# Mixer pass with the output projection one tile behind, and the second norm moved to the MLP pass

### What is the reference?

```python
mod = jax.nn.silu(c) @ w_ada[l] + b_ada[l]
sh1, sc1, g1, sh2, sc2, g2 = jnp.split(mod, N_MOD, axis=-1)
h = layer_norm(x) * (1.0 + sc1[:, None]) + sh1[:, None]
proj = h @ w_in[l]                                   # 1024 -> 3584
a_val, a_gate, u_pool, gate_a, gate_b = jnp.split(proj, [...], axis=-1)
ya = a_val * jax.nn.sigmoid(a_gate)
ya = causal_dwconv(ya, w_dw_a[l], b_dw_a[l])         # 31 taps, 512 channels
ya = jax.nn.silu(layer_norm(ya, ln_a_g[l], ln_a_b[l]))
ya = ya @ w_pw_a[l]
pooled = causal_multiscale_pool(u_pool)              # windows 2, 4, 8, 16
yb = jnp.einsum("bsgc,gcd->bsgd", pooled, w_pool[l]).reshape(bsz, s, D_MODEL) * pool_scale[l]
merged = jax.nn.sigmoid(gate_a) * ya + jax.nn.sigmoid(gate_b) * yb
mix = merged @ w_out[l]
x = layer_norm(ALPHA * x + g1[:, None] * mix, ln1_g[l], ln1_b[l])
h = layer_norm(x) * (1.0 + sc2[:, None]) + sh2[:, None]
up = causal_dwconv(h @ w_up[l], w_dw_f[l], b_dw_f[l])   # 1024 -> 2 x 2816
v, gt = jnp.split(up, 2, axis=-1)
f = (jax.nn.gelu(gt) * v) @ w_down[l]
x = layer_norm(ALPHA * x + g2[:, None] * f, ln2_g[l], ln2_b[l])
```

### What was edited?

In the mixer pass the output projection of a tile now runs inside the next tile, between its convolution and its third gate; the first two gates move ahead of the convolution. The input has two hT buffers, and the rows of the tile ahead are normalised and transposed in the middle of a tile. The channel sums are added up by VectorE first (`presum`), so each tile has one pair of fp32 matmuls instead of four. The second norm of tile 0 is done in the last tile of the mixer pass, with TensorE's transposes, as the ninth of the transposes ahead. Of the other tiles only its statistics are taken in the mixer pass; in the MLP pass rows of x1 are loaded again, normalised by ScalarE, stored row by row and read back through DMAs that transpose. The weights of g1 are applied in tile 1 instead of tile 0 (`fold`). Of 33 parts of the MLP weights, 21 are cast through DRAM, and 12 are loaded by casting DMAs straight from fp32 into SBUF.

```diff
+        def load_h2(it):
+
+            e.wait_ge(*t_u.at(it - 1, 43))
+            for h in range(2):
+                e.wait_ge(q_h2[h].sem, 32 * it)
+            for kc in range(KC):
+                e.dma_start(out=hT[0][:, kc, :], in_=h2_d[it * T:(it + 1) * T, kc * P:(kc + 1) * P],
+                            transpose=True).then_inc(q_hl.sem, 16)
...
-        def transposes2(it, banks):
-            for q, b in enumerate(banks):
-                pb = ps[:, b, :].bitcast(BF16)
-                e.wait_ge(*free[b])
-                for a in range(2):
-                    kc = 2 * q + a
-                    for s in range(NSUB):
-                        mm = e.transpose(pb[:, a * T + s * P:a * T + (s + 1) * P], xb[:, s, kc * P:(kc + 1) * P],
-                                         identb[:, :])
-                        if kc == 0:
-                            mm._wait_ge(*a_xn2.at(it, s))
-                mm.then_inc(t_tr2.sem, 1)
-                free[b] = a_h2.at(it, q // 2) if q % 2 == 0 else v_h2.at(it, q // 2)
...
-        def stats(it, c):
-            if c == 0:
-                for b in range(2):
-                    if b in free:
-                        e.wait_ge(*free[b])
-            e.matmul(ps[:, 0, :], lhsT=ones_f[:, :], rhs=yb[:, c, :], start=(c == 0), stop=(c == 3))._wait_ge(
-                *a_conv.at(it, 2 * c))
-            e.matmul(ps[:, 1, :], lhsT=ones_f[:, :], rhs=nrm[:, 2 + c % 2, :], start=(c == 0), stop=(c == 3))._wait_ge(
-                *a_conv.at(it, 2 * c + 1)).then_inc(t_stat.sem, 1)
-            if c == 3:
-                free[0] = v_z.at(it, 3)
-                free[1] = v_var.at(it, 0)
-
-        def gate(it, j, half=(0, 1)):
+        def stats(it):
+            for b in C:
+                e.wait_ge(*free[b])
+            e.matmul(ps[:, bank_mean, :], lhsT=ones_f[:, :], rhs=nrm[0], start=True, stop=True)._wait_ge(*v_sum.at(it, 4))
+            e.matmul(ps[:, bank_sq, :], lhsT=ones_f[:, :], rhs=nrm[2], start=True, stop=True)._wait_ge(
+                *v_sum.at(it, 5)).then_inc(t_stat.sem, 1)
+            free[bank_mean] = v_z.at(it, 3)
+            free[bank_sq] = v_var.at(it, 0)
...
+        def mix_out(it, s):
+
+            for h in range(2):
+                b = pair_o(it, s)[h]
+                for kc in range(KC):
+                    if s == 0 and h == 0:
+                        e.wait_ge(*p_merge.at(it, kc))
+                        if it == 0:
+                            e.wait_ge(*v_fold.at(0, kc))
+                    mm = e.matmul(ps[:, b, :], lhsT=mg[:, kc, s * P:(s + 1) * P],
+                                  rhs=wout[:, kc, h * 512:(h + 1) * 512], start=(kc == 0), stop=(kc == KC - 1))
+                    if kc == 0:
+                        into(mm, b)
+                mm.then_inc(t_o.sem, 1)
+                free[b] = v_res.at(it, 2 * s + h)
...
+            if it == 1:
+                mod_rows(2, ada_a, C)
+            gate(it, 0)
+            gate(it, 1)
             if it == 0:
                 e.wait_ge(*v_wt.at(0, 3))
             for c in range(4):
                 conv(it, c, conv_bank[c])
-                if c > 0:
-                    stats(it, c - 1)
-            if it == 0:
-                mod_rows(2, ada_a, A)
-            gate(it, 0, (0,))
-            stats(it, 3)
-            gate(it, 0, (1,))
-            gate(it, 1)
+            transposes(it + 1)
+            if it > 0:
+                mix_out(it - 1, 0)
+                mix_out(it - 1, 1)
+            stats(it)
+            if it > 0:
+                mix_out(it - 1, 2)
+                mix_out(it - 1, 3)
             gate(it, 2)
...
             branches(it, 2)
-            if it > 0:
-                transposes2(it - 1, banks_tr2)
             gate(it, 4)
...
+            if 1 <= it <= 6:
+                mod_quad(it - 1)
             branches(it, 6)
             branches(it, 7)
-            if it < last:
-                transposes(it + 1)
-            for s in range(NSUB):
-                for h in range(2):
-                    b = out_pair[s][h]
-                    for kc in range(KC):
-                        if s == 0 and h == 0:
-                            e.wait_ge(*p_merge.at(it, kc))
-                            if it == 0:
-                                e.wait_ge(*v_fold.at(0, kc))
-                        mm = e.matmul(ps[:, b, :], lhsT=mg[:, kc, s * P:(s + 1) * P],
-                                      rhs=wout[:, kc, h * 512:(h + 1) * 512], start=(kc == 0), stop=(kc == KC - 1))
-                        if kc == 0:
-                            into(mm, b)
-                    mm.then_inc(t_o.sem, 1)
-                    free[b] = v_res.at(it, 2 * s + h)
 
 
         for it in range(nt):
             for n in range(NFF):
-                if it == 0 and n == 14:
-                    transposes2(last, banks_tr2_last)
+                if it == 0 and n == 2:
+                    for s in range(NSUB):
...
         def normalise2(it, s):
-            if s == 0 and it < last:
-                e.wait_ge(*t_tr.at(it + 1, 3))
-            e.activation(out=xb[:, s, :], in_=xr[k_res(it, s) % NXR][:, :], func=AF.Identity, scale=rs2[:, s:s + 1],
-                         bias=nb2[:, s:s + 1])._wait_ge(*v_ln2.at(it, 12)).then_inc(a_xn2.sem, 1)
+            r = it * NSUB + s
+            k = (4 if s % 2 == 0 else 3) * (it - 1) + s // 2
+            e.wait_ge(q_xs[s % 2].sem, 16 * (k + 1))
+            if s < 2 and it > 1:
+                e.wait_ge(q_out[2].sem, 16 * (it - 1))
+            if s >= 2:
+                e.wait_ge(q_h2[s % 2].sem, 32 * (it - 1) + 16)
+            e.activation(out=xn2[:, s % 2, :], in_=xs[s % 2][:, :], func=AF.Identity, scale=rs2[:, r:r + 1],
+                         bias=mv2[:, r, 0:1])._wait_ge(*v_nb2.at(0 if it < last - 1 else 1, 0)).then_inc(a_xn2.sem, 1)
 
...
+        def presum(it, c):
+
+            e.wait_ge(*a_conv.at(it, 2 * c + 1))
+            if c == 1:
+                e.tensor_tensor(out=nrm[0], in0=yb[:, 0, :], in1=yb[:, 1, :], op=ALU.add).then_inc(v_sum.sem, 1)
+                e.tensor_tensor(out=nrm[2], in0=nrm[2], in1=nrm[3], op=ALU.add).then_inc(v_sum.sem, 1)
+            else:
+                e.tensor_tensor(out=nrm[0], in0=nrm[0], in1=yb[:, c, :], op=ALU.add)._wait_ge(
+                    *v_sum.at(it, 2 * c - 4)).then_inc(v_sum.sem, 1)
+                e.tensor_tensor(out=nrm[2], in0=nrm[2], in1=nrm[3], op=ALU.add)._wait_ge(
+                    *v_sum.at(it, 2 * c - 3)).then_inc(v_sum.sem, 1)
...
+            if it == 1:
                 e.wait_ge(*v_row.at(0, 1))
+                for kc in range(4):
+                    fold(kc)
+            for c in range(1, 4):
+                presum(it, c)
+            if it == 1:
+                for kc in range(4, KC):
+                    fold(kc)
+            if it > 0:
+                for s in range(2):
+                    mix_res(it - 1, s)
+                    mix_norm(it - 1, s)
...
+        def load_quad(m):
+            p, n = 3 + m // 2, 4 * (m % 2)
             e.dma_start(out=rg[:, :, :, :].rearrange("p n k c -> p (n k c)"),
-                        in_=wada_d[:, p, n * D:(n + 2) * D]).then_inc(q_rg.sem, 16)
+                        in_=wada_d[:, p, n * D:(n + 4) * D]).then_inc(q_rg.sem, 16)
+
+        def load_up(n):
+            e.dma_start(out=wup[n][:, :, :, :].rearrange("p w k c -> p w (k c)"),
+                        in_=wff_d[2 * n * P:(2 * n + 2) * P, :].rearrange("(w p) d -> p w d", p=P)).then_inc(
+                q_up[n].sem, 16)
+
+        def load_down(i):
+            a, b = DN_PARTS[i]
+            e.dma_start(out=wdn[:, a:b, :], in_=wff_d[(44 + a) * P:(44 + b) * P, :].rearrange(
+                "(c p) d -> p c d", p=P)).then_inc(q_dn[i].sem, 16)
...
+                if 0 < it < last and j in (1, 3, 5, 7) and (it > 1 or j > 3):
+                    cast_ffn(1)
+                if it > 0 and j == 0:
+                    e.wait_ge(*t_o.at(it - 1, 7))
```

More of the change, by code:

```diff
@@ L39 @@
 NCOLS = 444
+NDIR = 8
+NCAST = 21
 SB_BASE = 16512
@@ L182, in build_nc @@
     q_cast = sig("q_cast", 16)
-    q_xr = [sig("q_xr%d" % i, 16) for i in range(NXR)]
+    q_xr = [sig("q_xr%d" % i, 16) for i in range(NSUB)]
+    q_x2 = [sig("q_x2_%d" % i, 16) for i in range(2)]
     q_zero = sig("q_zero", 16)
@@ L220, in u_col, with k_front @@
         return cols[:, base + j * 44 + ch:base + j * 44 + ch + 1]
[L223 to L241, removed]
+    def k_front(it):
+        return it if it < 2 else 2 * it - 1
@@ L254, in build_nc @@
[L254 to L260, removed]
-    def sync_program(e):
[L264 to L270, removed]
+    gate_pair = (C, E, B, A, C, A, C, A)
@@ new lines, in sync_program, with load_norm @@
+        e.wait_ge(q_cast.sem, 16 * NCAST)
+        for n in (8, 9, 10, 11):
+            load_up(n)
+        store_x1(last - 1, 0)
+        load_up(12)
+        load_up(13)
+        store_x1(last - 1, 1)
+        load_res(last, 0)
+        load_up(14)
+        store_x1(last - 1, 2)
```

(75 more changed lines are left out.)

660 lines of the change are left out of this document (355 added, 305 removed).

### Where does the old version spend its time?

The page is one execution under the profiler, slowest core; times in us unless marked ns, Lnnn a source line. Parts: engine busy times, 40 slices in busy tenths (PEclk is TensorE's granted clock), DMA queues, the critical chain, the costliest instruction groups (busy, mean ns, idle before and its releaser), DMA issues.

```text
span 1856.3 us, 24839 instructions; the slowest of 8 cores (1817.7 to 1856.3 us)
## 1 busy us (share of the span) xinstructions
PE 1671.1 (90%) x8848; PEld 765.2 (41%) x8848; DVE 1229.2 (66%) x1765; ACT 846.3 (46%) x1556; POOL 511.5 (28%) x743
## 2 busy tenths in 40 slices
PE   0557987978999999999879999999999999999997
PEld 0223443333444444444334444444444444444443
DVE  2107745646574746574596886878869788697886
ACT  0315243542726253545446363563636536365460
POOL 2203221323222222313122042341414314143240
PEclk9868998989999999999998999999999999999999
DMA  9974473676657574733953201102011020111201
GB/s 180 165 158 137 107 139 93 143 158 139 159 123 171 112 174 98 182 88 107 262 176 131 91 1 57 58 24 91 1 68 46 23 91 1 69 46 37 78 1 57
DMA packets 66778, 187.69 MB, mean 101 GB/s; under 512 B 8656, under 2 KB 29392, under 8 KB 63568
## 3 DMA queue, kind: packets, MB, share of 16 engines
q1 hardware_dynamic: 56528, 143.37, 25.0%
q0 software_dynamic: 5520, 38.54, 13.8%
q10 hardware_dynamic: 4608, 4.20, 1.0%
HBM read 178.44 MB, written 63.47 MB: 130 GB/s over the span
## 4 chain that ended last, share of the span: by engine, by line
PE 66%; DMA 15%; ACT 9%; DVE 7%; issue 2%; SPq 1%; POOL 1%; DVEq 0%; ACTq 0%; POOLq 0%
PE ps L634 31%; PE ps L648 16%; DMA sb_xr<-x 6%; PE ps L490 5%; PE ps L614 5%; DMA glu<-sb_glu 3%; DMA sb_taps<-glu 3%; PE ps L500 3%; DVE sb_st L839 2%; PE ps L511 2%; PE ps L513 1%; ACT L670 1%; ACT sb_zT L764 1%; PE ps L532 1%; DMA sb_hT<-h 1%
## 5 line engine op out<-in xcount | busy, mean ns | idle before, releaser
L634 PE MATMUL ps<-sb_hT,sb_wup 128*128 128x512 bf16 x2816 | 614.7, 381 | 5.9 <-DVE sb_xr L1010 3.4
L490 PE MATMUL ps<-sb_hT,sb_win 128*128 128x512 bf16 x1792 | 402.5, 382 | 26.7 <-ACT sb_sc L727 24.6
L634 PEld LDWEIGHTS ps<-sb_hT,sb_wup 128*128 128x128 bf16 x2816 | 276.4, 98 | 342.7 <-issue 8.2
L648 PE MATMUL ps<-sb_wdn,sb_gT 128*128 128x512 bf16 x1408 | 305.2, 379 | 0.0
L490 PEld LDWEIGHTS ps<-sb_hT,sb_win 128*128 128x128 bf16 x1792 | 175.1, 98 | 244.7 <-ACT sb_sc L727 27.1
L1149 POOL TENSOR_TENSOR sb_gT<-sb_yg,sb_sc 128x512 bf16<-128x512 f32 x176 | 225.0, 1280 | 94.7 <-ACT sb_yg L802 94.7
L648 PEld LDWEIGHTS ps<-sb_wdn,sb_gT 128*128 128x128 bf16 x1408 | 137.7, 98 | 166.2
L816 ACT ACTIVATE sb_yg<-ps,sb_cols 128x512 f32<-128x512 f32 x176 | 137.2, 779 | 120.5 <-PE ps L634 120.2
L1134 POOL TENSOR_TENSOR sb_mg<-sb_sc 128x512 bf16<-128x512 f32 x64 | 84.6, 1325 | 354.4 <-DVE sb_sc L907 354.4
L839 DVE BATCH_NORM_STATS2 sb_st<-sb_xr 128x6 f32<-128x512 f32 x192 | 123.0, 683 | 64.3 <-DMA sb_xr<-x 59.8
L816 ACT ACTIVATE sb_sc<-ps,sb_cols 128x512 f32<-128x512 f32 x176 | 136.5, 775 | 47.5 <-PE ps L634 47.1
(11 more groups left out here) (95 smaller groups left out, 1611.4 us busy)
## 6 DMA issues: line engine op xcount, KB each, us to landing
sb_xr<-x SPq DMA_DIRECT2D x64, 512.0 KB, 7.2
sb_taps<-glu SPq DMA_DIRECT2D x128, 135.0 KB, 4.8
wsc<-wff POOLq DMA_DIRECT2D x33, 512.0 KB, 10.1
x<-sb_xr SPq DMA_DIRECT2D x32, 512.0 KB, 6.9
sb_xs<-x SPq DMA_DIRECT2D x32, 512.0 KB, 4.6
out<-sb_xs SPq DMA_DIRECT2D x32, 512.0 KB, 2.7
sb_wup<-wsc SPq DMA_DIRECT2D x22, 512.0 KB, 13.8
h<-sb_h2t SPq DMA_DIRECT2D x8, 1024.0 KB, 9.3
```

What stands on the lines that cost most here:

```text
L490: mm = e.matmul(ps[:, b, :], lhsT=win[:, k, kc, :], rhs=hT[:, kc, :], start=(kc == 0), stop=(kc == KC - 1))
L634: mm = e.matmul(ps[:, b, :], lhsT=wup[n][:, w, kc, :], rhs=hT[:, kc, :], start=(kc == 0), stop=(kc == KC - 1))
L648: mm = e.matmul(ps[:, b, :], lhsT=gT[:, n, s * P:(s + 1) * P], rhs=wdn[:, n, h * 512:(h + 1) * 512], start=(n == 0), stop=(n == NFF - 1))
```

### How long did it take before?

| before | |
|---|---|
| time, median of 3 | 1876.34 us (1870.68 to 2085.68) |
| the profiled execution, its own time / span of its slowest core | 1857.88 / 1856.3 us |
| cores, span | 1817.7 to 1856.3 us, granted clock 0.968 to 0.979 |
| TensorE (PE) busy | 1671.1 us, 90% |
| VectorE (DVE) busy | 1229.2 us, 66% |
| ScalarE (ACT) busy | 846.3 us, 46% |
| GpSimd (POOL) busy | 511.5 us, 28% |
| DMA | 187.69 MB, HBM read 178.44 MB, written 63.47 MB |
| TensorE busy 0 to 130 us / 820 to 935 us | 46.95 / 107.97 us |
| TensorE busy in each stretch of 120 us from 1060 to 1780 us | 120.00 us |

### What was expected?

The prediction took TensorE to bound both passes, with savings only in the mixer pass and hand-over: 46 + 13 + 18 + 32 - 8 = 101 us, from 1876 to about 1775 us, range 1730 to 1830 in 8 of 10 cases.

### Faster or slower?

Run time went down by 7.1%.

| | before | after |
|---|---|---|
| time, median | 1875.57 us | 1742.53 us |
| ratio, 95% interval | | 0.9295 [0.9243, 0.9346] |
| span of the slowest core in the profiled execution | 1856.3 us | 1741.6 us |
| TensorE busy | 1671.1 us, 90% | 1591.3 us, 91% |
| first MLP matmul | 907.67 us | 790.58 us |

The change makes the kernel 133 us faster. The difference of two such ratios is known to some 12 to 18 us, as their intervals reach 0.4 to 0.8 points to each side.

The account below looks back on a forecast made before the run.

Parts of the forecast that it names:

- That TensorE bounds both passes and only the mixer pass and the hand-over can give: Both passes: TensorE runs the MLP pass without a gap, so only the mixer pass and hand-over can give time back.
- Three of four pairs of statistics gone, 46 us: Mixer pass, channel statistics: 24 of 32 pairs of fp32 matmuls go, at 1.92 us each, saving 46 us.
- Transposes of the second norm gone, 13 us and 18 us for the eighth: Mixer pass: transposes of about 1.9 us in seven tiles go, 13 us; the eighth's wait and transposes, 18 us.
- Half of 64 us of waits, 32 us: TensorE's waits for taps and gate buffers, 130 to 935 us: 64 us, of which half, 32 us, was counted as saved.
- 8 us lost in tile 1: Tile 1 of the mixer pass: its folds sit ahead of the first projection, an estimated loss of 8 us.
- The head stays: First 130 us, TensorE busy 46.95 us while weights load: left as it is, no saving counted.
- The strongest other side, transposing DMAs that outlast 38.15 us of down-projection: MLP pass: if eight transposing DMAs took 60 us, seven tiles lose 154 us, about 1929 us; slower by over 2%: 0.11.

### Why was the prediction right, and where its steps missed?

The measured outcome, 133 us less (1875.57 to 1742.53 us), has one main cause in two parts of like size: in the middle of a mixer tile TensorE hardly waits any more for the other engines and DMA, so that taking its work away also shortens the tile. The first part is the second norm's move out of the mixer pass: with the second norm left out altogether, the kernel before ran 68 us faster (ratio 0.9637). The second is the output projection one tile behind, with the second hT buffer: with the sums on VectorE, the gates ahead of the convolution and the second norm left out, but the projection in its own tile, the kernel stood at 1798.35 us (0.9591), 56 us above the kernel after. With the projection one tile behind but the statistics ahead of all of it, the kernel after took 44 us more. The 56 us also hold the 12 of 33 weight casts that the change replaces by direct loads, and the folds moved to tile 1; what these are worth is not shown.

On the slowest cores, the two parts lie in different tiles. The second norm's lies in tiles 1 and 2 (111.3 and 108.0 us before, 95.1 and 95.7 us with it left out) and in the hand-over to the MLP pass. In tile 4 it brings nothing (97.0 us before, 97.8 us with it left out); there the time falls to 92.7 us with the sums and gates moved too, and to 82.2 us with the whole change.

Some of the 133 us is due to which core is slowest. In the profiled executions core 1, one of four that were 30 us and more ahead of the others before, went from 1819.5 to 1721.0 us, 98.5 us less; the slowest core went from 1856.3 to 1741.6 us.

The prediction (1775 us, range 1730 to 1830) held the time and the direction, and was 33 us short of the gain. About 18 us of these are how far the profiled execution of the kernel before, whose rows were the source of the terms, lay below its median; the rest is in the terms (101 us forecast, 114.8 us in the traces). Step by step:

- *That TensorE bounds both passes and only the mixer pass and the hand-over can give.* Right: the last seven MLP tiles took 807.4 us before and 807.7 us after.
- *Three of four pairs of statistics gone, 46 us.* The size was right where the order is the new one: with four pairs put back into the kernel after (and VectorE's sums kept), it took 51 us more. As a term that stands alone it was wrong: the sums on VectorE alone made the kernel before 29 us slower (1904.36 us, ratio 1.0154), with TensorE waiting 28.0 us for the sums, 20.7 us more for taps and 12.5 us more for gate buffers.
- *Transposes of the second norm gone, 13 us and 18 us for the eighth.* The work is gone. But leaving the second norm out alone gave 68 us, not 31 us, since it also held ring slots, so that loads started late (and took time on ScalarE and VectorE, which the run doesn't part from that): in tile 1 of the slowest core the rows of the next tile landed 22.57 us after their load began, VectorE waited 12.6 and 11.5 us for such rows in tiles 1 and 2, and TensorE 11.6 and 9.4 us behind it. With the second norm left out VectorE had no such wait in these tiles. The prediction had TensorE's waits in its rows as waits for gate buffers and did not follow them to the load. A slow landing is part of it: on core 1 the same load took 12.30 us from as late a start, and TensorE waited 1.3 us. The hand-over gave 17.2 us net: the 12.79 us wait went, and five new waits for VectorE in the first MLP tile, 0.65 + 2.29 + 1.42 + 0.65 + 6.49 = 11.5 us, came.
- *Half of 64 us of waits, 32 us.* This term was too small. Of the waits for taps and gate buffers 7.6 us are left from tile 1 on, 6.4 us for taps and 1.2 us for a gate buffer. From convolution 1 to convolution 7 TensorE's idle time fell by 43.1 us, and an estimated 5 us of slower clock went with it. Counting half assumed that a denser order on VectorE would make new waits; VectorE was busy for 61.3 of 82.2 us in tile 4, and TensorE did not wait for it there.
- *8 us lost in tile 1.* It was 14.8 us for the row of g1 and 5.8 us for the folds, 20.6 us. The first is again a late load of x: SyncE issues the last rows of tile 2 (204.36 us) only behind the taps of tile 1, which wait for the GLU store; VectorE stands 19.6 us for them, and only then adds the row of g1 that TensorE waits for.
- *The head stays.* 98.7 to 97.2 us to the first convolution.
- *The strongest other side, transposing DMAs that outlast 38.15 us of down-projection.* They did not: eight were issued from 1010.23 us on, and ScalarE began on their result at 1022.37 us, in SyncE's and ScalarE's timeline:

```profile
1010.23 10.58 SPq L431 DMA_TRANSPOSE sb_hT<-h  x8
```
```profile
1022.37 5.75 ACT L891 ACTIVATE sb_hT<-sb_hT,sb_modcols 128x512 bf16<-128x512 bf16 x8 [8.88 <-DMA sb_hT<-h]
```

That is 12.1 us from the first issue, and 10.58 us of them are the issuing of the eight. The 1.05 MB in 12.1 us are 87 GB/s. The Trainium skill's page "DMA: Bandwidth & Descriptors", in "Latency and other measured facts", gives an effective 261 GB/s for a transposing DMA with a non-contiguous middle dimension, measured on one kernel; by it 1.05 MB would take an estimated 4.0 us. The measurement decides, and it is three times that.

That the terms of a sum don't add up is the lesson: dropping three of four pairs of statistics costs 29 us in the old order, where VectorE's sums come new with it, and is worth 51 us in the new; the gates ahead of the convolution bring nothing in the old (ratio 1.0004) and 56 us in the new. The prediction counted the pairs as independent of the projection's place. That its sum came out near is partly luck: the waits gave more than was counted, tile 1 gave less, and what was left was smaller than the range.

### What carries over to other kernels?

Before crediting the removal of work from the busiest engine, ask what else was done during that work; if another engine or a round trip through DRAM was running under it, the time can come back as a wait. Here work of the tile before, with its own buffers, was the filler that let such removals pay. And a wait for a buffer is followed to its first cause: here it led over two engines to a load whose slot was released late. Where the time is that of the slowest core, compare it with a quick core of the same execution: in tile 1 the late slot did harm only where the load was slow as well.

### What did the runs show of the hardware that was not expected?

A short wait can cost more than its length. After 5.24 us of waiting (sums on VectorE alone, on the kernel before) and 5.56 us (statistics ahead of the projection, on the kernel after) TensorE ran the next pair of fp32 matmuls at a granted clock of 0.50, the lower of its levels, 1.2 GHz: 3.6 and 3.86 us where 1.72 us stand without a wait. Not every wait does this: in tile 4 of the kernel before, the group behind a wait of 2.99 us took 1.91 us, as its neighbours did.

The Trainium skill's page "TensorE: Matmul & The Clock Gate", section "HAM oscillation — how this bites in real kernels", says that a wait between groups of matmuls can make the clock gate throttle the engine again, so that the next group starts cold. On the two waits of over 5 us the traces agree: the two windows around the wait of 5.56 us show 0.80 and 0.50, and the one ahead of it 1.00.

Where TensorE doesn't stand still, in the MLP pass of the kernel before from 1060 to 1780 us, it was granted 1.00, 2.4 GHz, on the slowest core, with all eight cores at work: the 176 matmuls of a down-projection took 38.15 us, 217 ns each.

One and the same load of the program can land in very different times on two cores of one execution: the load behind the late slot took 22.57 us on core 3 and 12.30 us on core 1, begun 1 us apart. Cores 0, 3, 4 and 6 took 30 us and more longer for the whole kernel before than the other four. No run here shows why.
